# Where the merged branches' two parts are kept, and when they are made, in a hybrid encoder layer

## The edit

The two parts of `merged` get a place of their own, `m_hi` and `m_lo`, at the start of the arena, where the scan's `r_`, `k_`, `v_` and `wag` were and where the feed-forward's `gg` will be. The rounding and the remainder of a block are issued inside the last branch's loop, two columns behind the merge, and only the last two blocks' are left for after the loop. TensorE no longer waits for the last gate before the projection's first two tiles, only for the merge of column 5, and it waits for the merges of columns 6 and 7 before the tiles that use their banks.

```diff
         Q1 = RC * S
+        m_hi, m_lo = gg[:, 0:KC, 0, :], gg[:, 0:KC, 1, :]
@@ tensor
-            pe.wait_ge(*act.at(("gate", 0, KC - 1)))
-            first_tiles(lambda k: vec.at(("m lo", k)), h_hi, h_lo,
+            pe.wait_ge(*vec.at(("merge", 0, KC - 3)))
+            first_tiles(lambda k: vec.at(("m lo", k)), m_hi, m_lo,
                         [(L * TILES + T_WO + e, (T_WO + e) % HL, bank[4 + e][:, 0:S], True) for e in range(2)])
             for c in range(2, KC):
-                if c >= 4:
-                    pe.wait_ge(*vec.at(("x mixed", c - 4)))
+                pe.wait_ge(*vec.at(("x mixed", c - 4) if c >= 4 else ("merge", 0, KC - 4 + c)))
                 n = T_WO + c
-                col_tile(L * TILES + n, n % HL, bank[4 + c % 4][:, 0:S], h_hi, h_lo)
+                col_tile(L * TILES + n, n % HL, bank[4 + c % 4][:, 0:S], m_hi, m_lo)
@@ scalar, in branch_tiles
                         if order < 2 or e == 1:
                             hi(L, n + 1 + e + HL)
+                        if order == 2 and c + e >= 2:
+                            m_round(c + e - 2)
                         yield
+            def m_round(c):
+                sc.wait_ge(*vec.at(("merge", 0, c)))
+                SE.copy(m_hi[:, c, :], merged[:, c, :]).then_inc(*act.mark(("m hi", c)))
@@ scalar, behind branch_tiles(2, 0, 4, 4)
-            for c in range(KC):
-                sc.wait_ge(*vec.at(("merge", 0, KC - 1)))
-                used(T_WO - 1)
-                SE.copy(h_hi[:, c, :], merged[:, c, :]).then_inc(*act.mark(("m hi", c)))
+            for c in (KC - 2, KC - 1):
+                m_round(c)
@@ vector, in branch_tiles
                         if order < 2 or e == 1:
                             lo(L, n + 1 + e + HL)
+                        if order == 2 and c + e >= 2:
+                            m_rest(c + e - 2)
                         yield
+            def m_rest(c):
+                ve.wait_ge(*act.at(("m hi", c)))
+                TT(m_lo[:, c, :], merged[:, c, :], m_hi[:, c, :].bitcast(F), ALU.subtract)\
+                    .then_inc(*vec.mark(("m lo", c)))
@@ vector, behind branch_tiles(2, 0, 4, 4)
-            for c in range(KC):
-                ve.wait_ge(*act.at(("m hi", c)))
-                ve.wait_ge(*vec.at(("merge", 0, KC - 1)))
-                TT(h_lo[:, c, :], merged[:, c, :], h_hi[:, c, :].bitcast(F), ALU.subtract)\
-                    .then_inc(*vec.mark(("m lo", c)))
+            for c in (KC - 2, KC - 1):
+                m_rest(c)
```

## The computation

```python
gates = jax.nn.sigmoid(p_gate).reshape(B, S, N_BRANCH, D)
merged = gates[:, :, 0] * y_rw + gates[:, :, 1] * y_cv + gates[:, :, 2] * y_mla
x = x + merged @ w_o[i]
x = x + 0.5 * swiglu(rms_norm(x, norm_ffn2[i]), ffn2_w1[i], ffn2_w3[i], ffn2_w2[i])
```

## Baseline

| | before |
|---|---|
| time, median of 3 runs (lowest to highest) | 1732.7 us (1731.34 to 1738.39) |
| profiled execution, own time | 1740.08 us |
| profiled execution, span | 1738.1 us |
| mean granted TensorE clock | 0.964 |
| busy: TensorE matmul / VectorE / ScalarE / GpSimd | 93% / 69% / 45% / 5% |
| chain that ended last: TensorE / VectorE / issue / ScalarE / DMA | 79% / 8% / 6% / 4% / 3% |
| granted clock, 657 to 668 us (layer 0) and 1519 to 1530 us (layer 1) | 0.84 and 0.84 |
| granted clock, 634 to 657 us and 1497 to 1519 us | 1.00 and 1.00 |

### Profiler output for the unedited kernel

One profiled execution on the slowest core, in us unless ns is written; L12 is line 12 of the kernel. 1 busy time (PEld: TensorE's weight loads), 2 busy tenths in 40 slices (PEclk: granted clock), 3 DMA queues, 4 the chain that ended last, 5 costly groups with the idle time before them and its releaser, 6 DMA issues.

```text
span 1738.1 us, 43046 instructions
## 1 busy us (share of the span) xinstructions
PE 1608.8 (93%) x16861; PEld 1489.9 (86%) x16861; DVE 1203.0 (69%) x1784; ACT 778.3 (45%) x1195; POOL 94.7 (5%) x112
## 2 busy tenths in 40 slices
PE   6999999898978899999999999988999798999998
PEld 6999886778868789999889999867788686899997
DVE  4777675788675456777666786667887655667766
ACT  5444564472251245544444446534614412454444
POOL 1000020000020001000100002000000200010001
PEclk9999998999999999999999999989999898999999
DMA  5755531331021234555557555322311202445555
GB/s 184 270 183 183 182 122 61 98 100 61 27 74 39 87 102 161 190 182 181 191 182 243 182 185 175 103 74 85 110 39 39 82 21 85 144 151 195 182 183 193
DMA packets 62925, 231.55 MB, mean 133 GB/s; under 512 B 7024, under 2 KB 8048, under 8 KB 61840
## 3 DMA queue, kind: packets, MB, share of 16 engines
q1 hardware_dynamic: 61488, 221.41, 38.7%
q0 software_dynamic: 1248, 7.46, 1.2%
HBM read 228.09 MB, written 1.05 MB: 132 GB/s over the span
## 4 chain that ended last, share of the span: by engine, by line
PE 79%; DVE 8%; issue 6%; ACT 4%; DMA 3%; POOL 0%; DVEq 0%; ACTq 0%; SPq 0%; POOLq 0%
PE banks L545 16%; PE banks L546 15%; PE banks L547 15%; PE banks L612 9%; PE banks L613 5%; DMA raw<-in_stream 3%; PE banks L959 2%; PE banks L957 2%; DVE wlo L1443 2%; PE banks L948 1%; ACT whi L1108 1%; DVE arena L1882 1%; PE banks L837 1%; ACT arena L1286 1%; PE banks L723 1%
## 5 line engine op out<-in xcount | busy, mean ns | idle before, releaser
L1443 DVE TENSOR_TENSOR wlo<-raw,whi 128x1024 fp32r<-128x1024 f32 x417 | 511.5, 1230 | 302.0 <-ACT whi L1108 300.1
L1108 ACT CAST whi<-raw 128x1024 fp32r<-128x1024 f32 x417 | 436.3, 1050 | 456.4 <-PE banks L547 315.3
L545 PE MATMUL banks<-hx,whi 128*128 128x256 f32 x1696 | 489.6, 289 | 39.8 <-DVE wlo L1443 18.7
L546 PE MATMUL banks<-hx,whi 128*128 128x256 f32 x1696 | 485.1, 286 | 0.0
L547 PE MATMUL banks<-hx,wlo 128*128 128x256 f32 x1696 | 484.8, 286 | 0.0
L545 PEld LDWEIGHTS banks<-hx,whi 128*128 128x128 f32 x1696 | 330.6, 195 | 45.1 <-issue 32.3
L546 PEld LDWEIGHTS banks<-hx,whi 128*128 128x128 f32 x1696 | 330.8, 195 | 0.2
L547 PEld LDWEIGHTS banks<-hx,wlo 128*128 128x128 f32 x1696 | 330.7, 195 | 0.0
L545 PE MATMUL banks<-h,whi 128*128 128x256 f32 x896 | 272.4, 304 | 29.4 <-ACT arena L1206 17.6
L546 PE MATMUL banks<-h,whi 128*128 128x256 f32 x896 | 261.3, 292 | 0.0
L547 PE MATMUL banks<-h,wlo 128*128 128x256 f32 x896 | 260.4, 291 | 0.0
(11 more groups left out here) (291 smaller groups left out, 1869.3 us busy)
## 6 DMA issues: line engine op xcount, KB each, us to landing
raw<-in_stream SPq DMA_DIRECT2D x417, 512.0 KB, 3.4
arena<-in_wuq POOLq DMA_DIRECT2D x2, 1152.0 KB, 10.3
lo_w<-in_lora POOLq DMA_DIRECT2D x2, 1024.0 KB, 7.0
arena<-in_wukv POOLq DMA_DIRECT2D x2, 1024.0 KB, 13.5
xT<-in_x SPq DMA_DIRECT2D x1, 1024.0 KB, 5.0
out<-xT SPq DMA_DIRECT2D x8, 128.0 KB, 3.7
consts<-in_cst SPq DMA_DIRECT2D x1, 642.5 KB, 8.4
vec_t<-in_vecs POOLq DMA_DIRECT2D x3, 113.0 KB, 4.1
```

Of the source, the lines that this page charges most:

```text
L545: TE.matmul(o, wh, hi, start=first, stop=False, **kw)
L546: TE.matmul(o, wh, lo, start=False, stop=False, **kw)
L1108: SE.copy(whi[:, m % HL, :], raw[:, m % RAW, :]).then_inc(hi_ready, 1)
L1443: TT(wlo[:, m % HL, :], raw[:, m % RAW, :], whi[:, m % HL, :].bitcast(F), ALU.subtract)\
```

## Forecast, written ahead of the run

Bound taken: a serial handover at the branch stage's end. Per layer 3.6 us wait + 1.6 us clock - 0.35 us stall = 4.9 us, over two layers 9.8 us, giving 1723 us, range 1719 to 1730 us.

## On the chip

About level: a run takes 0.42% less time than it did.

| | before | after |
|---|---|---|
| time, median of 10 runs (lowest to highest) | 1732.93 us (1726.53 to 1738.39) | 1723.97 us (1723.08 to 1730.32) |
| ratio to before, 95% interval | | 0.9958 (0.9939 to 0.9977) |
| profiled execution: own time, span | 1740.08, 1738.1 us | 1723.21, 1721.5 us |
| mean granted TensorE clock | 0.964 | 0.974 |

The ratio is a gain of 0.42% (0.23 to 0.61%), or 7.3 us (4.0 to 10.6 us). Runs of one kernel scatter over more than this gain: 25 further runs of the kernel before lay between 1723.69 and 1738.99 us.

What follows compares the result with a forecast made beforehand.

Steps and rivals of the forecast that it cites:

- The idle time lies on the path: Between last branch product and output projection, TensorE's 3.6 us wait per layer counts in full towards the end time.
- The clock gives back as well: Behind that wait, granted clock of 0.69 then 0.50 loses 1.6 us of full-speed work per layer, to be regained.
- A short stall stays: At projection block 5, TensorE still waits about 0.35 us for its remainder, thought too short to lower the clock.
- the new place was taken to cost and give nothing: In the projection, the per-layer sum 3.6 + 1.6 - 0.35 = 4.9 us has no term for the operands' new place.
- The strongest counter-case: In four column pairs, copies delay next weights and lower the clock: 19 us outweighs 6.5 us, about 1745 us; slower: 0.04.
- the chance of 0.60: For the whole kernel, the chance given to a time faster by over 0.5%; within 0.5% had 0.36.

## Afterwards

### Why the prediction was right in its mechanism, and where a step missed

**The main cause.** Before, TensorE idled 3.64 us per layer between the last branch product and the projection, and its granted clock then fell from 1.00 to 0.50, the lower of its two levels. After the change it starts the projection's ready blocks at once, idles 0.45 us per layer, and keeps a granted clock of 1.00. All of this is sized in a stretch that begins ahead of the wait and ends behind it: from VectorE's start on the remainder of the projection's second weight tile to its start on that of the tile nine places later. The stretch fell from 31.30 to 26.22 us in layer 0 and from 31.31 to 26.22 us in layer 1: 10.2 us in all. The measured ratio of 0.9958 (0.9939 to 0.9977) is 4.0 to 10.6 us, which holds that.

**The idle time lies on the path: right.** The prediction took 3.6 us of idle time per layer as lost in full. With the roundings early but the start held back until the last block, TensorE idled 4.7 us, its clock fell to 0.50, the stretch took 31.90 us, and the kernel 1733.42 us, ratio 1.0010 (0.9989 to 1.0031): the whole gain gone. So it is the early start on ready blocks that pays, not the moved work by itself.

**The clock gives back as well: right, a little over-sized.** The prediction took 1.6 us per layer, from 2 us each at a granted clock of 0.69 and 0.50 behind the wait, and held that the idle time was the reason. With the handover left as before and its idle time filled with 28 matmuls the clock stayed at 1.00 and the stretch shortened by 1.47 us per layer. The term was too large because it counted a granted clock of 0.50 as half the pace. In the kernel before, the products at 0.50 came every 0.21 us, against 0.12 us at 1.00:

```profile
660.27 0.21 PE banks L547
...
663.05 0.21 PE banks L545
663.26 0.13 PE banks L546
```

The 16 products from 659.86 to 663.26 us took 3.40 us, where 16 x 0.12 = 1.92 us would have done: a loss of 1.48 us, which is what the filled idle time gave back. The Trainium skill, "TensorE: Matmul & The Clock Gate", section "HAM oscillation — how this bites in real kernels", describes matmul groups that start at the half clock because TensorE idled ahead of them. The trace agrees that the clock is lost to the idle time, with 0.50 behind 3.64 us of it and 1.00 when the same time is filled; it differs in that the group did not start at the lower clock, as the first six products behind the 3.64 us in layer 0 still came at full pace.

**A short stall stays: right, with 0.45 us for 0.35 us.** Block 5's remainder stands behind a weight remainder of 1.22 us on VectorE, and TensorE waits for it. The clock did not fall there. With the wait for the last gate put back, TensorE idled 1.3 us, the clock held at 1.00 too, and the stretch was 0.86 us longer than in the kernel after, which is the 1.3 us less the 0.45 us that no longer arise.

**The step that missed: the new place was taken to cost and give nothing.** With only the place changed, and wait and clock as before, the stretch was 0.35 us shorter per layer, as the projection's tiles came 2.83 instead of 2.88 us apart. The terms are then 3.64 - 0.45 = 3.19 us of wait, 1.47 us of clock and 0.35 us of place, together 5.01 of the measured 5.08 us; the last 0.07 us were not traced. The prediction's 4.9 us per layer came so near partly by luck: it over-sized the clock's term and left out the place's, and the two errors offset each other in part.

**The strongest counter-case did not come.** It was that the copies would delay the next weights in each pair of columns, and that every such stall would lower the clock. A delay did come, but a small one: in the pair at 646 us ScalarE began to round the next weight tile 0.85 us after the pair's first sigmoid, where before it began 0.54 us after, and the tile behind that one was on time again. TensorE did not feel it: it waits in 630 to 690 us, and in 1470 to 1550 us of layer 1, for nothing but the stall of 0.45 us. Nor did short idle times lower the clock, neither that of 0.45 us nor that of 1.3 us with the old wait put back.

**The total.** Predicted 1723 us with 1719 to 1730, measured 1723.97 us. By medians the gain is 9.0 us, or 0.52%, by the ratio 0.42% (0.23 to 0.61%), so the runs do not settle on which side of half a per cent it lies; the chance of 0.60 for more than that is neither borne out nor refuted. What blurs it is the scatter outside the change, in the scan above all: the kernel with only the place changed had a span 14.9 us under that of before, with 0.7 us from its edit, and one scan stage, the same in both programs, took 71.15 us at a granted clock of 1.00 where the execution before took 74.35 us at 0.95.

### What to carry to other kernels

Where a matmul engine waits for a block-wise conversion of its operand, give the converted blocks a place of their own if the old one is still being read (here by the gate tiles), convert each as soon as it is whole, and let the matmuls begin on the first ones while the last are still being made; converting early gave nothing here as long as the start waited for the last block. Price a wait with what the clock loses behind it: 3.6 us of idle time cost 1.5 us more here, while 0.45 and 1.3 us left the clock at 1.00. And where executions scatter by more than the change can give, measure a stretch that begins ahead of the change and ends behind it, in each layer, rather than the span.

### What the runs showed of the hardware that was not expected

TensorE's pace depended on where the activations lay. With the same program, weights and granted clock of 1.00, a tile of 24 matmuls came every 2.88 us with activations in `h` and every 2.83 us with them in the memory of `gg`. Before, 666 to 690 us, and with the place alone, 660 to 684 us (mean ns of one behind the busy time):

```profile
L546 PE MATMUL banks<-h,whi 128*128 128x256 f32 x49 | 13.9, 283 | 0.0
...
L546 PEld LDWEIGHTS banks<-h,whi 128*128 128x128 f32 x49 | 9.4, 192 | 0.0
```

```profile
L548 PE MATMUL banks<-gg,whi 128*128 128x256 f32 x46 | 12.8, 279 | 0.0
...
L548 PEld LDWEIGHTS banks<-gg,whi 128*128 128x128 f32 x46 | 8.6, 188 | 0.0
```

The weight loads shortened too, from 192 to 188 ns, though the weights lie where they did. Why is open; nothing here tells it apart.

In the kernel before, the clock did not fall during the idle time but behind it. The first six matmuls of the projection in layer 0, and the first seven in layer 1, still came at full pace, and then came those of 0.21 us:

```profile
659.74 0.12 PE banks L547
659.86 0.20 PE banks L545
660.05 0.22 PE banks L546
```

So the loss was booked to the projection's matmuls, 1.0 us after they had begun, and not to the wait that brought it on. With the start held back until the last block was ready, TensorE idled 4.7 us and already the second product came at 0.21 us.
